# Expert weights of a sparse FFN in six transfers of 2 MiB in place of twelve

## The chip, the cores and the metric

The kernel runs on one core of a Trainium2 chip. The metric is the device time of one execution in microseconds (us); lower is better. Two kernels are compared by the median of their runs.

## The reference

One decoder layer on 256 tokens of 1024 features, in float32. Two attention mixers (stick-breaking and MoBA, eight heads each) share one input projection; their gated sum goes through `w_out` into the residual `h`. Then comes a sparse FFN with 32 experts, of which each token takes the best four:

```
xt = rmsnorm(h); logits = xt @ w_router + b_router
gates = softmax over the top 4 logits, 0 elsewhere          # 256 x 32
for each expert e:
    hgu  = xt @ w_gate_up[e] + b_gate_up[e]                 # 1024 -> 2 x 1024
    gate = min(hgu[:, :1024], 7); up = clip(hgu[:, 1024:], -7, 7)
    y    = ((up + 1) * gate * sigmoid(1.702 * gate)) @ w_down[e] + b_down[e]
    acc += gates[:, e] * y
out = rmsnorm_final(h + acc)
```

An expert's weights are 8 MiB (`w_gate_up[e]`, 1024 rows of 8 KiB) and 4 MiB (`w_down[e]`, 1024 rows of 4 KiB), so the 32 experts read 384 MiB.

## The kernel before

**Stages.** The mixers take the first part of the run, the routing (norm, router logits, top 4, ranks of the tokens within each expert) a short middle part, and a loop over the 32 experts the rest. In the loop an expert works on 64 slots of tokens. SyncE issues the weight transfers, TensorE does the products, VectorE and ScalarE the work between them. Each engine runs its own program in order; semaphores join them.

**The ring.** `ring` holds one expert's weights: 12 slots of 1 MiB (8 KiB on each of 128 partitions). Slots 0 to 7 hold the eight blocks of 128 contraction rows of `w_gate_up[e]`, slots 8 to 11 two blocks of `w_down[e]` each. SyncE (`load_slot`, L308 and L313) fills a slot for the next expert as soon as TensorE has counted it used (`slot_used`), and TensorE waits for a slot's landing (`slot_in[s]`) before its first product from it. Before the loop the same memory holds the projection weights, and the first expert's slots are loaded as these fall free.

**One expert on TensorE**, in order: the bias (L978); blocks 0 and 1 of the gate and up product (L984); the scatter of the expert before (L958) and two transposes of its gates (L994); blocks 2 to 4; the gather of the next expert's tokens (L949, 48 small bf16 products); blocks 5 to 7. Then TensorE waits while VectorE and ScalarE form `h_t` (L754, L755, L545, L758, L760), transposes `h_t` in four pieces of 128 columns (L1001, where the piece is the operand that the array loads), waits for ScalarE's copy to `hT` (L547), and multiplies by `w_down` (L1010). A float32 product is two MATMUL records in the trace, a transpose one.

**Which row is where.** Partition p of gate-up block k holds contraction row 128k + p. The token matrix is kept as three bfloat16 pieces whose sum is the float32 value (`pieces`, made by ScalarE at L522, L527 and L535 with VectorE's differences at L674 and L694 between them); the gather takes columns 128k to 128k + 127 of a piece for block k, so that its result `xeT[:, k, :]` has the same rows on its partitions. VectorE's `take` (L723) applies the norm's gains from `gcol`. In the same way the transposes of `h_t` take 128 neighbouring columns each:

```
tp(bank[6][:, c * P:(c + 1) * P], h_t[:, c * P:(c + 1) * P], ident[:, :])
```

ScalarE issues some small late loads early on (L445 to L448, all counted in `late_in`), ahead of its evacuations of the projection's results (L466); VectorE waits for six of them before it splits the expert biases (L609 to L615).

Of the kernel before, what the change touches and what calls it, by code (L numbers as in the profile page):

```python
# [23 lines left out]
P = 128  # L24
# [22 lines left out]
def hybrid_layer(nc, x, norm_mix_g, w_in, w_proj_sb, w_proj_moba, w_out, rel_bias, norm_ffn_g,  # L47
# [14 lines left out]
    RING = 12  # L62
    SLOT = 2 * D
# [29 lines left out]
    with ctx:  # L93
        def sb(name, shape, dt=F32):
            return ctx.enter_context(nc.sbuf_tensor(name, shape, dt))

        def sem(name):
# [33 lines left out]
        gcol = sb("gcol", [P, 2 * KD])  # L131
        stat = sb("stat", [P, 64])
# [23 lines left out]
                  .rearrange("p (t d) -> p t d", t=NT) for i in range(3)]  # L156
        gate_t = gates[:, 0, 0:CH]
# [16 lines left out]
        def chunk_w(c):  # L174
            u = PLACE[c]
            return ring[:, 2 * u:2 * u + 2, :].rearrange("p a b -> p (a b)").rearrange("p (k n) -> p k n", k=KD)

        def flat(u0, u1):
            return ring[:, 2 * u0:2 * u1, :].rearrange("p a b -> p (a b)")
# [96 lines left out]
        def _(sp):  # L276
# [24 lines left out]
            gu = w_gate_up[0].rearrange("e (k p) n -> e k p n", p=P)  # L301
            dn = w_down[0].rearrange("e (k c p) n -> e k p c n", p=P, c=2)

            def load_slot(e, s):

                if s < KD:
                    src = gu[e, s] if isinstance(e, int) else gu[bass.ds(e, 1), s].rearrange("o p n -> p (o n)")
                    sp.dma_start(ring[:, s, :], src).then_inc(slot_in[s], 16)  # L308
                else:
                    dst = ring[:, s, :].rearrange("p (c n) -> p c n", c=2)  # L310
                    src = (dn[e, s - KD] if isinstance(e, int)
                           else dn[bass.ds(e, 1), s - KD].rearrange("o p c n -> p (o c) n"))
                    sp.dma_start(dst, src).then_inc(slot_in[s], 16)  # L313


            for s in (4, 5, 6, 7):
                if s == 4:
                    sp.wait_ge(unit_ps, LAST_UNIT[9] + 1)
                load_slot(0, s)
            sp.wait_ge(out_ps, 8)  # L320
            for s in (8, 9, 10, 11):
                load_slot(0, s)
            sp.wait_ge(out_ps, 12)
            for s in (0, 1, 2, 3):
                load_slot(0, s)
# [87 lines left out]
        def _(act):  # L413
# [32 lines left out]
            act.dma_start(router_w[:, :, :], w_router[0].rearrange("(k p) e -> p k e", p=P)).then_inc(late_in, 16)  # L446
            act.dma_start(b_rout[:, :], b_router[0].rearrange("(e o) -> e o", o=1)).then_inc(late_in, 16)
# [74 lines left out]
            nc.scalar.activation(pieces[0], scaled[:, :, :], ACT.Copy).then_inc(piece_rd, 1)  # L522
            act.wait_ge(logit_ps, 1)
            act.wait_ge(late_in, 16 * 7)
            nc.scalar.activation(logitT, bank[0][0:E, 0:T], ACT.Identity, bias=b_rout[:, 0:1]).then_inc(logit_rd, 1)
            act.wait_ge(piece_d, 2)
            nc.scalar.activation(pieces[1], res2, ACT.Copy).then_inc(piece_rd, 1)  # L527
# [7 lines left out]
            nc.scalar.activation(pieces[2], res2, ACT.Copy).then_inc(piece_rd, 1)  # L535
# [28 lines left out]
        def _(dve):  # L564
# [42 lines left out]
            dve.wait_ge(late_in, 16 * 6)  # L607
# [66 lines left out]
            V.tensor_tensor(res2, scaled[:, :, :], pieces[0], ALU.subtract).then_inc(piece_d, 1)  # L674
# [19 lines left out]
            V.tensor_tensor(res2, res2, pieces[1], ALU.subtract).then_inc(piece_d, 1)  # L694
# [27 lines left out]
            def take(bank7):  # L722
                return V.tensor_tensor(xeT, bank7.rearrange("p (k s) -> p k s", k=KD),  # L723
                                       gcol[:, KD:2 * KD].rearrange("p (k o) -> p k o", o=1)
                                       .to_broadcast([P, KD, SLOTS]), ALU.mult)

            def experts(done, r):
# [13 lines left out]
                with dve.Fori(0, E) as e:  # L741
# [11 lines left out]
                    dve.wait_ge(slot_used, (e + done) * RING + KD)  # L753
# [29 lines left out]
        def _(pe):  # L783
# [133 lines left out]
            pe.wait_ge(late_in, 16 * 7)  # L917
# [44 lines left out]
            def experts(done, r):  # L962
# [10 lines left out]
                with pe.Fori(0, E) as e:  # L973
# [6 lines left out]
                    for k in range(KD):  # L980
                        pe.wait_ge(slot_in[k], e * 16 + (done * 16 + 16))
                        for i in range(2):
                            for c in range(2):
                                ins = mm(bank[4 + i][SLOTS * c:SLOTS * (c + 1), :], xeT[:, k, :],  # L984
                                         ring[:, k, i * D + c * CH:i * D + (c + 1) * CH], start=False,
                                         stop=k == KD - 1)
                        ins.then_inc(slot_used, 1)
# [12 lines left out]
                    for c in range(4):  # L1000
                        ins = tp(bank[6][:, c * P:(c + 1) * P], h_t[:, c * P:(c + 1) * P], ident[:, :])  # L1001
                    ins.then_inc(hT_ps, 1)
                    pe.wait_ge(hT_rd, e + (done + 1))
                    for s in range(4):
                        pe.wait_ge(slot_in[KD + s], e * 16 + (done * 16 + 16))
                        for j in range(2):
                            k = 2 * s + j
                            rows = hT[:, k % 4, SLOTS * (k // 4):SLOTS * (k // 4) + SLOTS]
                            for c in range(2):
                                ins = mm(bank[6][SLOTS * c:SLOTS * (c + 1), :], rows,  # L1010
                                         ring[:, KD + s, j * D + c * CH:j * D + (c + 1) * CH], start=k == 0,
                                         stop=k == KD - 1)
                        ins.then_inc(slot_used, 1)
# [27 lines left out]
```

## Time and profile before

| | |
|---|---|
| median of 3 runs | 1309.89 us (1307.11 to 1310.67) |
| profiled execution, span of the program's own instructions | 1304.8 us |
| what lies around the span, against the median | 5.1 us |
| TensorE busy (matmuls) | 1151.2 us, 88% of the span |
| weight loads on TensorE / VectorE / ScalarE busy | 472.1 / 207.3 / 210.2 us |
| read from HBM | 435.74 MB |
| DMA, mean over the span | 335 GB/s |

The profiled execution is known by its span, from its first to its last instruction; a run's time has a little more around it. Busy times of engines overlap. The chain in the page follows the work that ended last back from the end, at each step to what released it, so its shares add up to the span. "PEld" is TensorE's loading of the operand that stays in the array, which can run beside the product before it. The granted clock (PEclk) is TensorE's, as a share of 2.4 GHz.

### The profile page before, as it was taken

To read this page: it belongs to the slowest core of one execution; us is meant where nothing else is said; L and a number is where in the kernel's file an instruction comes from. 1 tells how busy PE (TensorE), PEld (TensorE's weight loads), DVE (VectorE), ACT (ScalarE), POOL (GpSimd) and SP (SyncE) were. 2 spreads that over 40 slices of the span, in tenths; PEclk is the share of its full clock that TensorE was granted. 3 is DMA by queue.
4 is the path that set the end of the run, shared out by engine and by line. 5 is a ranking of instruction groups with operands and counts; after the bars stand their busy time and mean duration, and the time that the engine had idled before them with its cause. 6 is when DMAs were issued, how large, how long until landed. Compare 5 with 4: busy or idle time off the path is not lost.

```text
span 1304.8 us, 15767 instructions
## 1 busy us (share of the span) xinstructions
PE 1151.2 (88%) x6100; PEld 472.1 (36%) x6100; DVE 207.3 (16%) x424; ACT 210.2 (16%) x356; POOL 18.6 (1%) x68
## 2 busy tenths in 40 slices
PE   7999999878888888888888888888888888888884
PEld 6675444433333333333333333333333333333331
DVE  1301222231111111111111111111111111111112
ACT  2363230211111111111111111111111111111111
POOL 1010000000000000000000000000000000000000
PEclk9999999979899989999998999899989998999897
DMA  9913324339999999999999999999999999999970
GB/s 336 354 65 129 128 85 160 147 113 386 399 399 397 398 401 393 395 405 401 396 400 395 393 395 395 409 397 387 399 402 397 396 403 403 405 394 399 401 308 33
DMA packets 86624, 437.04 MB, mean 335 GB/s; under 512 B 7704, under 2 KB 7760, under 8 KB 53744
## 3 DMA queue, kind: packets, MB, share of 16 engines
q1 hardware_dynamic: 84880, 434.19, 83.8%
q10 hardware_dynamic: 1424, 1.57, 0.5%
q0 software_dynamic: 304, 1.06, 0.2%
q8 instruction: 10, 0.16, 0.1%
q14 instruction: 6, 0.05, 0.0%
HBM read 435.74 MB, written 1.06 MB: 335 GB/s over the span
## 4 chain that ended last, share of the span: by engine, by line
PE 88%; DVE 7%; ACT 4%; issue 1%; DMA 0%; DVEq 0%; SPq 0%; ACTq 0%
PE bank L984 35%; PE bank L1010 22%; PE bank L818 6%; PE bank L958 5%; PE bank L815 4%; PE bank L949 4%; PE bank L901 2%; PE bank L912 2%; DVE gates L758 2%; DVE gates L760 2%; DVE gates L754 2%; PE bank L1001 2%; ACT gates L545 2%; ACT gates L547 1%; PE bank L978 1%
## 5 line engine op out<-in xcount | busy, mean ns | idle before, releaser
L984 PE MATMUL bank<-ring,gates 128*64 128x512 f32 x2048 | 460.1, 596 | 0.0
L1010 PE MATMUL bank<-ring,gates 128*64 128x512 f32 x1024 | 286.9, 724 | 22.0 <-ACT gates L547 22.0
L984 PEld LDWEIGHTS bank<-ring,gates 128*64 128x64 f32 x2048 | 140.9, 137 | 252.1 <-issue 244.9
L754 DVE TENSOR_SCALAR gates<-bank 128x512 f32<-128x512 f32 x32 | 22.1, 691 | 862.0 <-PE bank L984 862.0
L1010 PEld LDWEIGHTS bank<-ring,gates 128*64 128x64 f32 x1024 | 84.0, 166 | 205.3 <-issue 174.7
L1001 PE MATMUL bank<-ident,gates 128*128 128x128 f32 x128 | 21.1, 289 | 95.9 <-DVE gates L760 95.9
L818 PE MATMUL bank<-ring,colsT 128*128 128x512 f32 x192 | 85.0, 596 | 0.0
L545 ACT ACTIVATE gates<-gates 128x512 f32<-128x512 f32 x32 | 20.1, 629 | 398.7 <-DVE gates L754 398.7
L958 PE MATMUL bank<-gates,scatter_w 64*128 64x512 f32 x264 | 65.6, 615 | 0.7 <-ACT gates L550 0.7
L550 ACT ACTIVATE gates<-bank 128x512 f32<-128x512 f32 x32 | 19.1, 597 | 290.2 <-PE bank L1010 290.2
L949 PEld LDWEIGHTS bank<-onehot,qkT 128*128 128x128 bf16 x1584 | 49.1, 99 | 28.7 <-issue 26.0
L815 PE MATMUL bank<-colsT,ring 128*128 128x256 f32 x256 | 58.6, 387 | 0.0
L1001 PEld LDWEIGHTS bank<-ident,gates 128*128 128x128 f32 x128 | 13.4, 140 | 123.2 <-issue 123.2
L949 PE MATMUL bank<-onehot,qkT 128*128 128x64 bf16 x1584 | 53.1, 195 | 2.3 <-ACT qkT L535 2.3
L815 PEld LDWEIGHTS bank<-colsT,ring 128*128 128x128 f32 x256 | 48.7, 193 | 7.4
L818 PEld LDWEIGHTS bank<-ring,colsT 128*128 128x128 f32 x192 | 35.7, 190 | 43.4 <-issue 43.3
L540 ACT ACT_TABLE_LOAD x32 | 41.1, 1283 | 0.6
L958 PEld LDWEIGHTS bank<-gates,scatter_w 64*128 64x128 f32 x264 | 22.7, 186 | 43.1 <-issue 41.5
L542 ACT ACTIVATE scatter_w<-bank 128x256 f32<-128x256 f32 x32 | 12.3, 383 | 137.9 <-PE bank L994 137.9
L547 ACT ACTIVATE gates<-bank 128x512 f32<-128x512 f32 x32 | 19.1, 597 | 73.4 <-PE bank L1001 73.4
L901 PE MATMUL bank<-ring,yT 128*128 128x512 f32 x64 | 27.7, 594 | 0.0
L912 PE MATMUL bank<-ring,colsT 128*128 128x512 f32 x64 | 27.6, 592 | 0.0
(168 smaller groups left out, 501.2 us busy)
## 6 DMA issues: line engine op xcount, KB each, us to landing
ring<-in_w_gate_up_dram SPq DMA_DIRECT2D x256, 1024.0 KB, 9.0
ring<-in_w_down_dram SPq DMA_DIRECT2D x128, 1024.0 KB, 7.1
ring<-in_w_in_dram SPq DMA_DIRECT2D x10, 2048.0 KB, 18.9
ring<-in_w_out_dram SPq DMA_DIRECT2D x1, 4096.0 KB, 13.7
ring<-in_w_proj_sb_dram SPq DMA_DIRECT2D x1, 2048.0 KB, 7.6
ring<-in_w_proj_moba_dram SPq DMA_DIRECT2D x1, 2048.0 KB, 13.4
resid<-in_x_dram SPq DMA_DIRECT2D x2, 512.0 KB, 3.7
bias<-u_scratch POOLq DMA_DIRECT2D x1, 1024.0 KB, 12.6
```

The source lines that it names most:

```text
L540: nc.scalar.activation(stat[:, 61:62], stat[:, 6:7], ACT.Sigmoid)
L545: nc.scalar.activation(sig_t, gate_t, ACT.Sigmoid, scale=SWIGLU_ALPHA).then_inc(sig_rd, 1)
L754: V.tensor_scalar(gate_t, bank[4][:, :], SWIGLU_LIMIT, None, ALU.min).then_inc(gate_rd, 1)
L815: ins = mm(bank[u % 2][:, 0:T], w[:, k, j * P:(j + 1) * P], colsT[:, k, :], start=k == 0, stop=k == KD - 1)
L818: ins = mm(bank[u % 2][:, :], colsT[:, k, j * P:(j + 1) * P], w[:, k, :], start=k == 0, stop=k == KD - 1)
L901: ins = mm(bank[n % 4][:, :], yT[:, 4 * m + k, t * P:(t + 1) * P], w[:, k, c * CH:(c + 1) * CH], start=k == 0, stop=k == 3)
L912: ins = mm(bank[2 * t + c][:, :], colsT[:, k, t * P:(t + 1) * P], wo_sb[:, k, c * CH:(c + 1) * CH], start=k == 0, stop=k == KD - 1)
L949: ins = mm(bank[7][:, k * SLOTS:(k + 1) * SLOTS], pieces[i][:, t, k * P:(k + 1) * P], onehot[:, t, :], start=n == 0, stop=n == 3 * NT - 1)
L958: ins = mm(bank[2 * t + c][:, :], scatter_w[r, t, :], y_t[r, :], start=False, stop=True, skip_group_check=True)
L984: ins = mm(bank[4 + i][SLOTS * c:SLOTS * (c + 1), :], xeT[:, k, :], ring[:, k, i * D + c * CH:i * D + (c + 1) * CH], start=False, stop=k = ...
L1001: ins = tp(bank[6][:, c * P:(c + 1) * P], h_t[:, c * P:(c + 1) * P], ident[:, :])
L1010: ins = mm(bank[6][SLOTS * c:SLOTS * (c + 1), :], rows, ring[:, KD + s, j * D + c * CH:j * D + (c + 1) * CH], start=k == 0, stop=k == KD - 1)
```

## The change

The ring has 6 slots of 2 MiB (16 KiB on each partition) in place of 12 of 1 MiB, and each slot is one transfer. Partition p of gate-up slot s now holds rows 256s + 2p and 256s + 2p + 1, which lie next to each other in HBM, and partition p of a down slot holds four neighbouring rows. For the products to stay right, three things follow the new order of rows: the bfloat16 pieces are stored with even and odd columns of each 256 apart (`piece_rows`, `by_rows`), the gains come in that order in a tile `gslot` of their own, loaded by one more small DMA from ScalarE's queue, and the transposes of `h_t` take every fourth column. TensorE waits for a slot, and counts it used, once for two gate-up blocks and once for four down blocks.

```diff
-    RING = 12
-    SLOT = 2 * D
+    RING = 6
+    GU = 4
+    SLOT = 4 * D
...
+        piece_rows = [p.rearrange("p t (s r q) -> p (t s) q r", r=2, q=P) for p in pieces]
+
+        def by_rows(t):
+            return t.rearrange("p t (s q r) -> p (t s) q r", q=P, r=2)
...
-            gu = w_gate_up[0].rearrange("e (k p) n -> e k p n", p=P)
-            dn = w_down[0].rearrange("e (k c p) n -> e k p c n", p=P, c=2)
+            gu = w_gate_up[0].rearrange("e (s p r) n -> e s p (r n)", p=P, r=2)
+            dn = w_down[0].rearrange("e (s p r) n -> e s p (r n)", p=P, r=4)
...
+                sp.dma_start(ring[:, s, :], piece).then_inc(slot_in[s], 16)
...
+                act.dma_start(gslot[:, :, :], norm_ffn_g[0].rearrange("(s p r) -> p s r", p=P, r=2)
+                              ).then_inc(late_in, 16)
...
-            nc.scalar.activation(pieces[0], scaled[:, :, :], ACT.Copy).then_inc(piece_rd, 1)
+            nc.scalar.activation(piece_rows[0], by_rows(scaled[:, :, :]), ACT.Copy).then_inc(piece_rd, 1)
...
-            V.tensor_tensor(res2, scaled[:, :, :], pieces[0], ALU.subtract).then_inc(piece_d, 1)
+            V.tensor_tensor(by_rows(res2), by_rows(scaled[:, :, :]), piece_rows[0], ALU.subtract).then_inc(piece_d, 1)
...
-                                       gcol[:, KD:2 * KD].rearrange("p (k o) -> p k o", o=1)
+                                       gslot[:, :, :].rearrange("p s (r o) -> p (s r) o", o=1)
...
-                        pe.wait_ge(slot_in[k], e * 16 + (done * 16 + 16))
+                        if k % 2 == 0:
+                            pe.wait_ge(slot_in[k // 2], e * 16 + (done * 16 + 16))
...
-                        ins.then_inc(slot_used, 1)
+                        if k % 2 == 1:
+                            ins.then_inc(slot_used, 1)
...
-                        ins = tp(bank[6][:, c * P:(c + 1) * P], h_t[:, c * P:(c + 1) * P], ident[:, :])
+                        ins = tp(bank[6][:, c * P:(c + 1) * P], h_t[:, c::4], ident[:, :])
...
-                    for s in range(4):
-                        pe.wait_ge(slot_in[KD + s], e * 16 + (done * 16 + 16))
-                        for j in range(2):
-                            k = 2 * s + j
+                    for s in range(2):
+                        pe.wait_ge(slot_in[GU + s], e * 16 + (done * 16 + 16))
+                        for j in range(4):
+                            k = 4 * s + j
```

The other two pieces and the second difference are rewritten as the first ones are, the counts of `late_in` go up by one, and the slots of the first expert are loaded in the same order as before.

SyncE's queue before, for the first expert (slots 4 to 7, then 8 to 11, then 0 to 3; the waits are for the projections whose weights held the same memory):

```order
L308 DMA ring<-in_w_gate_up_dram 128x2048 [waits unit_ps]
L308 DMA ring<-in_w_gate_up_dram 128x2048 x3
L313 DMA ring<-in_w_down_dram 128x2x1024 [waits out_ps]
L313 DMA ring<-in_w_down_dram 128x2x1024 x3
L308 DMA ring<-in_w_gate_up_dram 128x2048 [waits out_ps]
```

The same place now:

```order
L316 DMA ring<-in_w_gate_up_dram 128x4096 [waits unit_ps]
L316 DMA ring<-in_w_gate_up_dram 128x4096
L316 DMA ring<-in_w_down_dram 128x4096 [waits out_ps]
L316 DMA ring<-in_w_down_dram 128x4096
L316 DMA ring<-in_w_gate_up_dram 128x4096 [waits out_ps]
```

Every transfer stands behind the wait it stood behind before; there are half as many, each twice as long per partition.

TensorE in the loop before, from the gather to the down product (L949 is the gather, L1001 the transposes of `h_t`, L1010 the product with `w_down`):

```order
L949 MATMUL bank<-onehot,qkT 128x64 [waits onehot_rd]
L949 MATMUL bank<-onehot,qkT 128x64 x47
L984 MATMUL bank<-ring,gates 64x512 [waits slot_in5]
L984 MATMUL bank<-ring,gates 64x512 x3
L984 MATMUL bank<-ring,gates 64x512 [waits slot_in6]
L984 MATMUL bank<-ring,gates 64x512 [waits slot_in7]
L1001 MATMUL bank<-ident,gates 128x128 [waits h_rd,gT_rd]
L1001 MATMUL bank<-ident,gates 128x128 x3
L1010 MATMUL bank<-ring,gates 64x512 [waits slot_in8,hT_rd]
L1010 MATMUL bank<-ring,gates 64x512 [waits slot_in9]
```

The same place now:

```order
L955 MATMUL bank<-onehot,qkT 128x64 [waits onehot_rd]
L955 MATMUL bank<-onehot,qkT 128x64 x47
L992 MATMUL bank<-ring,gates 64x512 x4
L992 MATMUL bank<-ring,gates 64x512 [waits slot_in3]
L992 MATMUL bank<-ring,gates 64x512 x7
L1009 MATMUL bank<-ident,gates 128x128 [waits h_rd,gT_rd]
L1009 MATMUL bank<-ident,gates 128x128 x3
L1018 MATMUL bank<-ring,gates 64x512 [waits slot_in4,hT_rd]
L1018 MATMUL bank<-ring,gates 64x512 x7
L1018 MATMUL bank<-ring,gates 64x512 [waits slot_in5]
```

The products are the same in number, shape and order; half of the waits on slots are gone, and the block behind the gather belongs to a slot that was waited for ahead of it.

## Rows read from the trace of the kernel before

**Rows 1.** The page: GB/s in 40 slices, and the chain's shares.

```profile
GB/s 336 354 65 129 128 85 160 147 113 386 399 399 397 398 401 393 395 405 401 396 400 395 393 395 395 409 397 387 399 402 397 396 403 403 405 394 399 401 308 33
PE 88%; DVE 7%; ACT 4%; issue 1%; DMA 0%; DVEq 0%; SPq 0%; ACTq 0%
```

**Rows 2.** Windows: 30 experts together, then four successive experts.

```profile
core 0: us, PE busy (x) PEld busy (x) DVE busy (x) ACT busy (x) POOL busy (x), PEclk, DMA share, GB/s
309.96:1258.00 948.04, 837.50 (x4862) 300.45 (x4860) 126.92 (x240) 110.78 (x180) 6.98 (x30) 0.93 0.99 398
562.72:595.35 32.63, 28.94 (x165) 10.22 (x162) 4.23 (x8) 3.69 (x6) 0.23 (x1) 0.90 1.00 402
595.35:626.71 31.36, 27.68 (x164) 10.00 (x162) 4.23 (x8) 3.69 (x6) 0.23 (x1) 0.95 0.99 396
626.71:658.00 31.29, 27.61 (x164) 9.93 (x162) 4.23 (x8) 3.69 (x6) 0.23 (x1) 0.95 1.00 394
658.00:689.02 31.02, 27.33 (x166) 9.91 (x162) 4.23 (x8) 3.69 (x6) 0.23 (x1) 0.94 1.00 402
```

**Rows 3.** The chain through one expert: start us, us, what.

```profile
626.71 0.43 PE bank L978 x4
627.14 3.43 PE bank L984 x16
...
638.16 1.51 PE bank L949 x48
...
645.02 0.70 DVE gates L754
...
647.97 0.64 PE bank L1001 x4
...
648.63 0.61 ACT gates L547
...
649.28 8.72 PE bank L1010 x32
```

**Rows 4.** Waits of SyncE's queue: us in total, times, longest.

```profile
SPq L308 <- PE bank L984: 441.6, 248, 30.2
```

**Rows 5.** The page's DMA issues: count, KB each, median us to landing.

```profile
ring<-in_w_gate_up_dram SPq DMA_DIRECT2D x256, 1024.0 KB, 9.0
ring<-in_w_in_dram SPq DMA_DIRECT2D x10, 2048.0 KB, 18.9
```

**Rows 6.** Timeline, transposes of one expert: start us, us, ..., idle before.

```profile
616.58 0.42 PEld L1001 LDWEIGHTS bank<-ident,gates 128*128 128x128 f32 x4 [3.85 <-issue]
616.61 0.63 PE L1001 MATMUL bank<-ident,gates 128*128 128x128 f32 x4 [3.00 <-DVE gates L760]
```

**Rows 7.** VectorE's groups by line: busy us, mean ns, idle before.

```profile
L636 DVE TENSOR_REDUCE mx<-att_s 128x1 f32<-128x256 f32 x8 | 3.3, 409 | 0.0
L691 DVE TENSOR_REDUCE sel<-att_a 128x64 f32<-128x256 f32 x1 | 0.6, 586 | 0.0
```

**Rows 8.** Timeline of the routing.

```profile
257.10 1.91 ACT L522 ACTIVATE qkT<-scaled 128x2048 bf16<-128x2048 f32 x1
259.04 2.29 DVE L674 TENSOR_TENSOR values<-scaled,qkT 128x2048 f32<-128x2048 f32 x1 [2.65 <-ACT qkT L522]
...
261.37 1.91 ACT L527 ACTIVATE qkT<-values 128x2048 bf16<-128x2048 f32 x1 [0.78 <-DVE values L674]
...
264.02 2.28 DVE L694 TENSOR_TENSOR values<-values,qkT 128x2048 f32<-128x2048 f32 x1
...
268.97 1.89 ACT L535 ACTIVATE qkT<-values 128x2048 bf16<-128x2048 f32 x1
...
270.92 2.74 PE L949 MATMUL bank<-onehot,qkT 128*128 128x64 bf16 x48 [2.26 <-ACT qkT L535]
```

**Rows 9.** Timeline around the small late loads.

```profile
14.40 1.49 ACTq L447 DMA_DIRECT2D b_rout<-in_b_router_dram  x1
...
20.41 0.38 ACT L466 ACTIVATE qkT<-bank 128x256 f32<-128x256 f32 x1 [3.07 <-PE bank L815]
...
33.96 1.22 DVE L609 CAST bgu<-gates 96x2048 bf16<-96x2048 f32 x1 [20.69 <-DMA gfin<-in_norm_final_g_dram]
...
60.01 0.56 DVE L626 SCALAR_TENSOR_TENSOR att_s<-bank,att_e 128x384 f32<-128x384 f32 x1 [16.44 <-ACT att_e L480]
```

More of the change, by code:

```diff
@@ L175, in chunk_w @@
             u = PLACE[c]
-            return ring[:, 2 * u:2 * u + 2, :].rearrange("p a b -> p (a b)").rearrange("p (k n) -> p k n", k=KD)
+            return ring[:, u, :].rearrange("p (k n) -> p k n", k=KD)
         def flat(u0, u1):
-            return ring[:, 2 * u0:2 * u1, :].rearrange("p a b -> p (a b)")
+            return ring[:, u0:u1, :].rearrange("p a b -> p (a b)")
         wp_sb = flat(4, 5).rearrange("p (k n) -> p k n", k=4)
@@ L299, in _ @@
             sp.dma_start(wo_sb, w_out[0].rearrange("(k p) n -> p k n", p=P)).then_inc(wout_in, 16)
-            gu = w_gate_up[0].rearrange("e (k p) n -> e k p n", p=P)
-            dn = w_down[0].rearrange("e (k c p) n -> e k p c n", p=P, c=2)
+            gu = w_gate_up[0].rearrange("e (s p r) n -> e s p (r n)", p=P, r=2)
+            dn = w_down[0].rearrange("e (s p r) n -> e s p (r n)", p=P, r=4)
             def load_slot(e, s):
[L306 to L317, printed above, removed]
+                src = gu if s < GU else dn
+                q = s if s < GU else s - GU
+                piece = src[e, q] if isinstance(e, int) else src[bass.ds(e, 1), q].rearrange("o p n -> p (o n)")
+                sp.dma_start(ring[:, s, :], piece).then_inc(slot_in[s], 16)
+            for s in (2, 3):
+                if s == 2:
                     sp.wait_ge(unit_ps, LAST_UNIT[9] + 1)
@@ L320, in _ @@
             sp.wait_ge(out_ps, 8)
-            for s in (8, 9, 10, 11):
+            for s in (4, 5):
                 load_slot(0, s)
             sp.wait_ge(out_ps, 12)
-            for s in (0, 1, 2, 3):
+            for s in (0, 1):
                 load_slot(0, s)
@@ L446, in _ @@
             act.dma_start(router_w[:, :, :], w_router[0].rearrange("(k p) e -> p k e", p=P)).then_inc(late_in, 16)
+            with nc.allow_non_contiguous_dma(reason="two gains in a run"):
+                act.dma_start(gslot[:, :, :], norm_ffn_g[0].rearrange("(s p r) -> p s r", p=P, r=2)
+                              ).then_inc(late_in, 16)
             act.dma_start(b_rout[:, :], b_router[0].rearrange("(e o) -> e o", o=1)).then_inc(late_in, 16)
@@ L534, in _ @@
             act.wait_ge(piece_d, 3)
-            nc.scalar.activation(pieces[2], res2, ACT.Copy).then_inc(piece_rd, 1)
+            nc.scalar.activation(piece_rows[2], by_rows(res2), ACT.Copy).then_inc(piece_rd, 1)
             def experts(done):
@@ L693, in _ @@
             dve.wait_ge(piece_rd, 2)
-            V.tensor_tensor(res2, res2, pieces[1], ALU.subtract).then_inc(piece_d, 1)
+            V.tensor_tensor(by_rows(res2), by_rows(res2), piece_rows[1], ALU.subtract).then_inc(piece_d, 1)
             dve.wait_ge(pexp, 2)
@@ L980, in experts @@
                     for k in range(KD):
[L981 removed]
+                        if k % 2 == 0:
+                            pe.wait_ge(slot_in[k // 2], e * 16 + (done * 16 + 16))
                         for i in range(2):
                             for c in range(2):
+                                n0 = (k % 2) * 2 * D + i * D + c * CH
                                 ins = mm(bank[4 + i][SLOTS * c:SLOTS * (c + 1), :], xeT[:, k, :],
[L985 to L987 removed]
+                                         ring[:, k // 2, n0:n0 + CH], start=False, stop=k == KD - 1)
+                        if k % 2 == 1:
+                            ins.then_inc(slot_used, 1)
                         if k == 1:
```

15 lines of the change are left out of this document (8 added, 7 removed).

## The prediction, on record before the run

> **What bounds the kernel now.** I read the chain first, since it says which engine's work adds up to the span: 88% of it is TensorE, and transfers have 0% [rows 1]. The slices of the DMA say the opposite at first sight: from the tenth on they move about 400 GB/s [rows 1], and over 30 experts the DMA engines are 0.99 busy [rows 2]. Two engines at their limit at once would be a coincidence, so the next question is who waits for whom. SyncE waits for TensorE: 248 waits of the gate-up loads for products that free a slot, 441.6 us in all [rows 4]. TensorE never waits for a slot: in the chain through one expert the products follow each other from 626.71 to the end of the last gate-up block at about 645.0, then come VectorE's and ScalarE's steps and the transposes, and from 649.28 the down product [rows 3]. No piece between them is a transfer. So the loop is bound by TensorE's own work and by the 4.3 us between its two products. The rate of 398 GB/s is the demand: 12 MiB, or 12.58 MB, in the 948.04 / 30 = 31.60 us of an expert [rows 2] gives just that.
>
> How far ahead are the transfers? A slot that is freed is needed one expert later. A load lands 9.0 us after its issue at the median [rows 5], and the expert takes 31.0 us or more [rows 2], less the 1.7 us that its own block takes (3.43 / 2 [rows 3]): about 20 us early.
>
> The experts are not equal: 32.63, 31.36, 31.29, 31.02 us [rows 2], and the long one has the lowest granted clock, 0.90. TensorE falls to the lower of its levels (1.2 of 2.4 GHz) after the pause between the products, and how much of the down product runs there differs: that product took 8.72 us in the expert of 31.29 [rows 3]. Long ones come once in four.
>
> **The change, part by part.**
>
> *Six transfers for twelve.* Nothing in TensorE's chain waits for a transfer, so a faster one shortens nothing. What it costs if the cover thins out: a slot of 2 MiB is now free only after its second block (or fourth down block), and needed a period minus that stretch later. The longest stretch is two blocks with the gather between, 3.43 + 1.51 = 4.9 us [rows 3]; the least time to the need is 31.0 - 4.9 = 26.1 us. Its landing is bounded from above by twice 9.0 = 18.0 us, or by the 18.9 us of the 2 MiB loads of the projection [rows 5]. At least 7 us stay. Cost 0.
>
> *Half of the slot waits and counts on TensorE.* They pass without a gap in the chain [rows 3], so leaving them out gains 0. VectorE and ScalarE wait for the same last products as before.
>
> *One more small load on ScalarE's queue.* Its issue is bounded by 0 and by the longest of its neighbours, 1.49 us, and ScalarE then idles 3.07 us for TensorE ahead of the second evacuation [rows 9]: covered. The last small load lands later by that much or a little more; VectorE's bias split that waits for it begins at 33.96 and is followed by 16.44 us of waiting [rows 9]. Cost 0. Without these covers it would be 1 to 2 us, once.
>
> *The bfloat16 pieces in the new order.* The elements are as many as before, but one operand of each of five operations jumps between two stretches, one element here, one there. L522, L674, L694 and L535 lie on the path to the first gather, which waits for L535; L527 ends at 263.28 and is waited for from 264.02 at the earliest, so it has 0.74 us of cover [rows 8]. No row has such an access on ScalarE. On VectorE the nearest is a reduction that reads with long steps: 586 ns for 256 elements against 409 for the reduction of 256 neighbouring ones [rows 7], 0.69 ns an element more (some of it may be the 64 results that it writes). For 2048 elements that is 1.42 us. Bounds: from below 0, as a faster access than to neighbours is excluded; from above 1.42 us on all five, 4 x 1.42 + (1.42 - 0.74) = 6.4 us. I take VectorE's two, which the row is nearest to, and nothing for ScalarE's: **+2.8 us**, once.
>
> *Transposes of every fourth column.* This is the term that counts 32 times. The operand that is loaded into the array now steps by 16 bytes. No row of TensorE shows a step. Before, four loads lie in 0.42 us and four transposes in 0.63 [rows 6]: three of the loads run beside the transpose before them, the first has no cover. Bounds for one load: 0, and VectorE's 0.69 ns x 128 = 0.09 us. Bounds for an expert: 0, and four times 0.09 = 0.36 us, all uncovered. Whether a load slower by 0.09 still fits beside a transpose, the rows can't tell. I take the first load at 0.09 and the other three as covered: 32 x 0.09 = **+2.8 us**; the bounds are 0 and 11.4 us.
>
> The Trainium skill, in "Advanced Engine Details and Errata", section "SBUF Cachelines", says that SBUF has lines of 16 bytes, that two accesses to a line are needed for full speed, and that an access to another line each time is penalised. A step of four float32 is such an access, so the rule speaks against this change, and no row here shows it on TensorE. By the rule the transposes go towards the upper bound, +11.4 us in place of +2.8, and the sum to 1324.1; by the rows it stays open, and I keep the first load alone.
>
> *What the clock adds.* A later start of the down product shifts it against the clock's fall. The rows bound this without a model: if the long expert never came, eight of them would save 32.63 - 31.22 = 1.41 us each, 11.3 us in all; if all 32 were long, 24 would lose 1.41, 33.8 us [rows 2]. I take 0: the pattern holds. I think a delay more likely to bring more long ones than fewer, since the long one is the expert in which the down product meets the low clock for longest.
>
> **Sum.** 0 + 0 + 0 + 2.8 + 2.8 = +5.6 us on the profiled execution's span of 1304.8, so 1310.4; with the 5.1 us that lie between it and the median of the runs shown, 1309.89 + 5.6 = 1315.5, rounded to **1315 us**, 0.4% slower. A difference of 0.3%, 3.9 us, is about what a measurement of this kernel tells from none.
>
> **Rivals.**
>
> 1. *The new order costs nothing*: steps are as fast as neighbours on all engines, and the larger transfers are hidden as above. For it speaks that 409 to 586 ns may be the reduction's 64 results and that the first load's cost is only argued; against it the one row with a step. Time: 1309.9, with up to 2.8 us if only the routing pays: same.
>
> 2. *The clock's pattern turns worse*: all four loads are exposed (0.36 us an expert, 11.4 us), or long experts come once in three. Then of 32 experts 10.7 are long in place of 8, +3.8 us, besides the delay itself. Together +8 to +18 us with the routing: 1318 to 1328. It decides from the point at which one load outlasts the transpose beside it.
>
> 3. *Faster, by the same clock*: the shift takes the down product out of the long low stretch. From three long experts fewer (4.2 us) this beats the noise; all eight gone give 1309.9 - 11.3 = 1298.6. Against it: nothing in the change makes the transposes end earlier.
>
> 4. *The transfers become the bound*: the 16 KiB runs move more slowly than now. Demand is 398 GB/s [rows 2]; at the 354 GB/s of the second slice, where the projection's weights come in, 12.58 MB take 35.5 us, 3.9 us an expert more, or some 100 us after the cover is used up: about 1410. For it speaks only the DMA's 0.99; against it that longer runs should not be slower than shorter ones, and slices of up to 409 GB/s [rows 1].
>
> The Trainium skill, in "DMA: Bandwidth & Descriptors", section "Rules for kernel authors", asks for at least 1 MiB per DMA, and the table under "Bandwidth" has 16 MiB ahead of 1 MiB, 425 against 341 GB/s. By that rule alone the loop's loads would be quicker with 2 MiB; with the transfers 20 us early it changes no term of the sum, and the trace has 394 to 402 GB/s with 1 MiB already, as they queue behind each other.
>
> **How the numbers follow.** My forecast, +3 to +8 us with the pattern kept: 0.39. No cost, within 3 us: 0.34. The worse pattern: 0.17. Faster: 0.07. Transfers bound: 0.03. Of the forecast, 0.07 ends below 3.9 us and counts as same. So slower has 0.32 + 0.17 + 0.03 = 0.52, same 0.34 + 0.07 = 0.41, faster 0.07. The range goes from 1306, just at the edge of same, to 1326, which takes in most of the worse pattern; outside it lie most of the faster case, the transfers and the tail of the pattern, about 0.15.
>
> **What would show it.** Transfers: the ring's loads are half as many, each lands in 10 to 18 us, and still no wait of TensorE ends with a DMA; the DMA's busy share falls below 0.99 if longer runs cost less. Transposes: the group of four in the timeline takes 0.63 us (nothing), 0.7 (the first load alone) or up to 1.0 (all four). Routing: L674's successor takes 2.29 or about 3.7 us, and L522's 1.91 or more. Clock: the sequence of four expert lengths and the granted clock of each. I am wrong if the loop's mean moves from 31.60 us with the transposes unchanged, if a transfer ends a wait of TensorE, or if ScalarE's strided writes cost more than all the rest.

## The result and the profile after

The changed kernel takes **1341.43 us** (median, 1338.17 to 1343.07) against 1308.5 us (1306.81 to 1310.67): a ratio of 1.025, 95% interval 1.023 to 1.0271. It is slower, as forecast, but by 33 us in place of 5, and outside the range. The profiled execution's span is 1340.0 us against 1304.8, and the 35.2 us between them are what has to be found.

The page of the changed kernel first, the lines that answer to [rows 1, 5].

```profile
GB/s 333 339 63 126 126 128 127 126 0 260 381 402 403 386 402 404 385 403 403 385 403 402 385 402 403 385 402 395 376 392 385 403 402 387 402 403 385 403 322 32
PE 86%; DVE 6%; ACT 5%; issue 1%; ACTq 1%; DMA 0%; DVEq 0%; SPq 0%
...
ring<-in_w_gate_up_dram SPq DMA_DIRECT2D x128, 2048.0 KB, 9.3
```

The transfers did what was asked of them: half as many, each of 2 MiB landing in 9.3 us where 1 MiB took 9.0 (10 to 18 were expected), and the chain still gives DMA 0%. What is new is a slice with 0 GB/s, the ninth (268 to 302 us): that is the routing. Its timeline, to be read against [rows 8] (start us, us, engine, line):

```profile
257.67 9.24 ACT L528 ACTIVATE qkT<-scaled 128x2048 bf16<-128x2048 f32 x1
266.94 2.29 DVE L680 TENSOR_TENSOR values<-scaled,qkT 128x2048 f32<-128x2048 f32 x1 [9.97 <-ACT qkT L528]
269.27 9.23 ACT L533 ACTIVATE qkT<-values 128x2048 bf16<-128x2048 f32 x1 [2.18 <-DVE values L680]
278.54 2.29 DVE L700 TENSOR_TENSOR values<-values,qkT 128x2048 f32<-128x2048 f32 x1 [6.51 <-ACT qkT L533]
283.49 9.21 ACT L541 ACTIVATE qkT<-values 128x2048 bf16<-128x2048 f32 x1
292.76 2.48 PE L955 MATMUL bank<-onehot,qkT 128*128 128x64 bf16 x43 [9.58 <-ACT qkT L541]
```

Each of ScalarE's three copies takes 9.2 us where it took 1.9; VectorE's two differences take 2.29 us as before. The first gather begins at 292.76 in place of 270.92, 21.84 us later. Next comes the product with `b_down` (L977, L971 before). Windows from its start to that of the first expert, first of the changed kernel:

```profile
core 0: us, PE busy (x), PEclk, DMA share, GB/s
295.50:302.55 7.05, 7.05 (x9) 0.50 0.00 1
```

and of the kernel before:

```profile
273.66:277.34 3.68, 3.68 (x9) 0.96 0.01 2
```

The same product at the lower level of the clock: 3.4 us more. This cannot be put down to the change. The kernel with a fifth transpose, further down, runs the program of before up to its first expert, and its first gather begins at 270.93 us against 270.92. In it the product takes as long as in the changed kernel (busy us, mean ns, where the kernel before has 3.8 and 615):

```profile
L971 PE MATMUL bank<-bias,yT 32*128 32x512 f32 x8 | 7.2, 1076 | 0.0
```

Most runs of the kernel before take 1309.9 to 1311.3 us, a few 1306.7 to 1307.1, and with the 1.7 us that a run takes beyond its span (1341.71 against 1340.0) the profiled execution of 1304.8 us is one of the few. So the 5.1 us that the table of before puts around the span hold this product's 3.4 us too, and against most runs of before (1310.43, the median of 19) the change costs 31.0 us. That the product is what sets the few apart is read from traces of different kernels; no kernel was traced with it at both levels.

In the loop, 30 experts together and three in a row, against [rows 2]:

```profile
core 0: us, PE busy (x) PEld busy (x) DVE busy (x) ACT busy (x) POOL busy (x), PEclk, DMA share, GB/s
336.06:1291.77 955.71, 845.15 (x4863) 306.17 (x4861) 126.90 (x240) 110.78 (x180) 6.98 (x30) 0.93 0.95 395
431.61:464.35 32.74, 29.05 (x164) 10.37 (x162) 4.23 (x8) 3.69 (x6) 0.23 (x1) 0.90 0.92 383
464.35:495.80 31.45, 27.77 (x164) 10.15 (x162) 4.23 (x8) 3.69 (x6) 0.23 (x1) 0.95 0.96 401
495.80:527.18 31.38, 27.70 (x164) 10.11 (x162) 4.23 (x8) 3.69 (x6) 0.23 (x1) 0.95 0.96 400
```

The long expert, the one at 0.90, now comes once in three, and the mean is 955.71 / 30 = 31.86 us against 31.60. The DMA's busy share falls from 0.99 to 0.95 at nearly the same rate: the longer runs do cost the engines less, which nobody waits for. The transposes of one expert, against [rows 6]:

```profile
421.65 0.56 PEld L1009 LDWEIGHTS bank<-ident,gates 128*128 128x128 f32 x4 [3.85 <-issue]
421.68 0.72 PE L1009 MATMUL bank<-ident,gates 128*128 128x128 f32 x4 [3.00 <-DVE gates L766]
```

0.72 us for the group in place of 0.63. Last the start, against [rows 9] (ACTq is ScalarE's own issuing of DMAs):

```profile
14.55 1.46 ACTq L451 DMA_DIRECT2D gslot<-in_norm_ffn_g_dram  x1
16.04 4.52 ACTq L453 DMA_DIRECT2D b_rout<-in_b_router_dram  x1
20.59 0.47 ACTq L454 DMA_DIRECT2D gfin<-in_norm_final_g_dram  x1
21.10 0.66 ACT L472 ACTIVATE qkT<-bank 128x256 f32<-128x256 f32 x2 [7.57 <-issue]
...
21.63 5.63 PE L821 MATMUL bank<-colsT,ring 128*128 128x256 f32 x25 [1.66 <-ACT qkT L472]
```

The new load's own issue takes 1.46 us, but the issue behind it takes 4.52 where it took 1.49, so ScalarE comes late to its first evacuation (21.10, where it was at 16.96) and TensorE idles 1.66 us at 21.63.

**The sum of the span's difference.** Up to the first gather 21.84 (0.57 of it left from the start: L528 begins at 257.67, L522 at 257.10), the `b_down` product 3.4, so that the loop begins 25.2 us later (302.55 against 277.34). Then the loop: 30 experts 955.71 - 948.04 = 7.7, the first and the last 2.3. Together 35.2. Of these, 4.3 are not the change's: the product's 3.4 and 0.9 of the first expert, which takes 33.51 us here against 32.62, but also 33.47 in the kernel with the costly reorderings undone, further down, whose loop is as fast as before and whose product ran at the lower level as well. What is left is 30.9 us, as the medians have it.

### The profile page after: what moved, and what is told of

It reads as the page before. It is cut to its first block, busy times and chain, and to the rows that moved or that the text cites. A ratio compares the mean times of both kernels' runs of the same rounds, so it can differ in the third digit from the quotient of the medians.

```text
span 1340.0 us, 15018 instructions
## 1 busy us (share of the span) xinstructions
PE 1164.3 (87%) x6100; PEld 478.6 (36%) x6100; DVE 207.4 (15%) x424; ACT 231.3 (17%) x356; POOL 18.6 (1%) x68
## 4 chain that ended last, share of the span: by engine, by line
PE 86%; DVE 6%; ACT 5%; issue 1%; ACTq 1%; DMA 0%; DVEq 0%; SPq 0%
PE bank L992 34%; PE bank L1018 22%; PE bank L824 6%; PE bank L964 5%; PE bank L955 4%; PE bank L821 4%; PE bank L907 2%; PE bank L918 2%; PE bank L1009 2%; DVE gates L764 2%; DVE gates L766 2%; DVE gates L760 2%; ACT gates L551 2%; ACT gates L553 1%; PE bank L984 1%
## 5 line engine op out<-in xcount | busy, mean ns | idle before, releaser
L992 PE MATMUL bank<-ring,gates 128*64 128x512 f32 x2048 | 460.7, 597 | 0.0
L1018 PE MATMUL bank<-ring,gates 128*64 128x512 f32 x1024 | 294.4, 740 | 22.0 <-ACT gates L553 22.0
L1009 PEld LDWEIGHTS bank<-ident,gates 128*128 128x128 f32 x128 | 17.9, 209 | 123.2 <-issue 123.2
L548 ACT ACTIVATE scatter_w<-bank 128x256 f32<-128x256 f32 x32 | 12.3, 383 | 141.8 <-PE bank L1002 141.8
```

What stands on the lines that cost most here:

```text
L1009: ins = tp(bank[6][:, c * P:(c + 1) * P], h_t[:, c::4], ident[:, :])
L1018: ins = mm(bank[6][SLOTS * c:SLOTS * (c + 1), :], rows, ring[:, GU + s, j * D + c * CH:j * D + (c + 1) * CH], start=k == 0, stop=k == KD - 1)
```

## The experiments

The theory at this point: (A) ScalarE's writes, in which consecutive elements land 128 elements apart, cost some 21 us, the transposes with their effect on the clock about 10, the small load 1 to 2, the longer transfers nothing. The rival (B): something in the 2 MiB slots costs time too, since their release is coarser and the pattern of the experts changed.

**Two parts undone, one at a time.** In the first kernel ScalarE writes runs of neighbours and reads every second float32 instead.

```diff
-            nc.scalar.activation(piece_rows[0], by_rows(scaled[:, :, :]), ACT.Copy).then_inc(piece_rd, 1)
+            nc.scalar.activation(piece_runs[0], by_runs(scaled[:, :, :]), ACT.Copy).then_inc(piece_rd, 1)
```

> The changed kernel with one thing undone: ScalarE makes the three bfloat16 pieces in an order in which it writes neighbours and reads every second float32 (8 bytes apart), where the changed kernel writes to two stretches in turn. Theory A (the jumping write is what costs): each of the three operations returns from 9.2 us to about 1.9, all three lie on the path, so 21 to 22 us go, and a further 3 to 4 us as the product with b_down behind them meets the high clock again: about 1317 us. Rival B (any rearranged access on ScalarE costs, the reading too): the three stay well above 1.9 us, and the time stays above 1330.

Measured: 1319.55 us (1317.92 to 1320.85), 1.0071 of before [1.005, 1.0092]: 21.9 us below the changed kernel. One of its copies in the timeline, and its loop in a window:

```profile
264.50 2.03 ACT L537 ACTIVATE qkT<-values 128x2048 bf16<-128x2048 f32 x1 [0.34 <-DVE values L684]
```

```profile
313.99:1269.57 955.58, 845.01 (x4864) 306.04 (x4861) 127.06 (x240) 110.81 (x180) 7.02 (x30) 0.93 0.95 395
```

2.03 us for a copy, and a loop as slow as the changed kernel's. The product with `b_down` ran mostly at the higher level (4.03 us, from 277.02 to 281.05), as expected; that the time is not lower still lies ahead of the copies, the first of which begins at 260.12 us, 2.45 later than in the changed kernel. Both have the small load in the same place.

In the second kernel the down rows keep their old order, so that the transposes read neighbours; ScalarE's writes stay as changed.

```diff
-            dn = w_down[0].rearrange("e (s p r) n -> e s p (r n)", p=P, r=4)
+            dn = w_down[0].rearrange("e (s j p) n -> e s p j n", p=P, j=4)
...
-                        ins = tp(bank[6][:, c * P:(c + 1) * P], h_t[:, c::4], ident[:, :])
+                        ins = tp(bank[6][:, c * P:(c + 1) * P], h_t[:, c * P:(c + 1) * P], ident[:, :])
```

> The changed kernel with the down weights in the old row order (four runs of 4 KiB on a partition, still two transfers of 2 MiB), so that the transposes of h_t take neighbouring columns again. Theory A (the stepping load delays the down product by 0.09 us an expert, and the clock answers with a long expert in three instead of one in four): the group of four transposes returns from 0.73 to 0.64 us, the pattern to four, the mean expert from 31.86 to 31.58 us, and the time falls by 9 to 10 us to about 1332. Rival B (the pattern of three comes from the transfers or from where the loop starts against the clock): the pattern and the time stay, within 4 us of 1341.

Measured: 1331.58 us (1331.33 to 1332.35), 1.0163 [1.0144, 1.0182]. Its windows:

```profile
336.10:1283.80 947.70, 837.13 (x4862) 300.52 (x4860) 127.06 (x240) 110.81 (x180) 7.02 (x30) 0.93 0.97 398
...
336.10:367.11 31.01, 27.32 (x164) 9.91 (x162) 4.24 (x8) 3.69 (x6) 0.23 (x1) 0.94 0.98 403
367.11:399.74 32.63, 28.95 (x165) 10.23 (x162) 4.24 (x8) 3.69 (x6) 0.23 (x1) 0.90 0.96 386
399.74:431.10 31.36, 27.67 (x164) 9.99 (x162) 4.24 (x8) 3.69 (x6) 0.23 (x1) 0.95 0.98 401
431.10:462.40 31.30, 27.61 (x164) 9.95 (x162) 4.23 (x8) 3.69 (x6) 0.23 (x1) 0.95 0.99 405
```

The pattern of four is back, and with it the loop of before (948.04 [rows 2]). So the loop's loss belongs to the down rows' new order and the head's to ScalarE's writes. The edit also gives up the 16 KiB runs of the down rows; the fifth transpose below brings the same loss without any such run, so that the stepped transposes are enough to explain it.

**The costly reorderings undone, and the slots alone.** The third kernel joins the two edits and issues the small load last; gate-up still comes in 16 KiB runs. The fourth keeps all rows in the old order and only has six transfers of 2 MiB; its edit for gate-up:

```diff
-            gu = w_gate_up[0].rearrange("e (s p r) n -> e s p (r n)", p=P, r=2)
+            gu = w_gate_up[0].rearrange("e (s j p) n -> e s p j n", p=P, j=2)
```

> The changed kernel with ScalarE's writes and the down rows undone as in the two others, and the small load of the gains put behind the others on ScalarE's queue: what stays is six transfers of 2 MiB, gate-up in 16 KiB runs with its rows reordered. Theory A (all of the loss is access patterns and the small load; the transfers are hidden): 1307 to 1312 us, the same as before. Rival B (the larger slots themselves cost): 4 us or more above before. Rival C (they gain something that the losses covered): below 1304.

> The kernel before with six transfers of 2 MiB and nothing else: no row is reordered, runs stay 8 and 4 KiB, waits on slots are as few as in the changed kernel. Theory A: the same as before within 0.3%, and no wait of TensorE ends with a transfer. Rival B: the coarser slots make loads late or the missing waits speed TensorE up, a change of 4 us or more.

Measured: 1310.26 us, 0.9994 [0.9984, 1.0004], and 1310.81 us, 1.0002 [0.9991, 1.0014], where one of ten runs took 6391 us and moves nothing in the median. Theory B falls: neither the 2 MiB slots nor gate-up's 16 KiB runs are worth anything here, up or down.

**The accesses by themselves.** The kernel before with extra copies and transposes whose results nobody uses.

```diff
+            copy(half, flat_in)
+            copy(spare, flat_in)
+            copy(runs_of(half, 2), steps_of(flat_in, 2))
+            copy(runs_of(spare, 2), steps_of(flat_in, 2))
+            copy(steps_of(half, 2), runs_of(flat_in, 2))
+            copy(half.rearrange("p (q r) -> p r q", r=2), flat_in.rearrange("p (r q) -> p r q", r=2))
+            copy(half.rearrange("p (q r) -> p r q", r=16), flat_in.rearrange("p (r q) -> p r q", r=16))
```

> The kernel before with extra instructions that compute nothing the output needs: seven copies on ScalarE of 2048 elements per partition (to bfloat16 and to fp32 contiguous, to both with consecutive elements 128 apart, from a read with consecutive elements 128 apart, to bfloat16 with a step of 2 and of 16 elements), two on VectorE (contiguous, and with consecutive elements 128 apart), and transposes whose load reads columns 1, 2, 3, 4 and 8 elements apart, 24 of each. If the 9.2 us came from writing consecutive elements far apart, the copies that jump in the write take about 9 us and the one that jumps in the read about 2; if it came from the short inner loop of two elements, the reading copy takes about 9 us too. If the slower load of every fourth column comes from the step in bytes, it grows from step 1 to step 8; if any step costs the same, steps 2 to 8 take alike.

The seven copies in this order, one window each (us, ACT busy):

```profile
core 0: us, ACT busy (x), PEclk, DMA share, GB/s
257.12:259.04 1.92, 1.90 (x1) 1.00 1.00 418
259.06:261.00 1.94, 1.92 (x1) 1.00 0.64 262
261.01:270.25 9.24, 9.22 (x1) 0.61 0.00 2
270.26:274.02 3.76, 3.75 (x1) 0.50 0.00 0
274.04:276.41 2.37, 2.35 (x1) 0.50 0.00 0
276.43:278.92 2.49, 2.47 (x1) 0.50 0.00 0
278.93:287.70 8.77, 8.76 (x1) 0.50 0.00 0
```

The jump in the write costs 9.22 us in bfloat16 and 3.75 in float32; the same jump in the read costs 2.35, so the inner loop of two is not to blame. A bfloat16 write that steps by 2 elements takes 2.47, by 16 elements 8.76: it is far jumps of 2-byte writes that are slow. (The busy sums hold ScalarE alone, as VectorE's contiguous and jumping casts, 1.22 and 5.30 us, ran beside the first three.) The loads of the transposes, with steps of 3, 4, 8, 1 and 2 float32 (min/median/max ns):

```profile
L966 PEld LDWEIGHTS bank<-ident,scaled x8: 193/198/212, 293.6 to 294.5; 128*128 128x128 f32 x8
L966 PEld LDWEIGHTS bank<-ident,scaled x9: 199/209/210, 294.5 to 295.4; 128*128 128x128 f32 x9
L966 PEld LDWEIGHTS bank<-ident,scaled x9: 191/193/209, 295.4 to 296.3; 128*128 128x128 f32 x9
L966 PEld LDWEIGHTS bank<-ident,scaled x9: 139/140/193, 296.3 to 297.2; 128*128 128x128 f32 x9
L966 PEld LDWEIGHTS bank<-ident,scaled x8: 139/208/209, 297.2 to 298.0; 128*128 128x128 f32 x8
```

140 ns for neighbours and 193 to 209 for any step: the price does not grow with it. A smaller step would have saved nothing. (The kernel ran once, in 1343.02 us; only its single instructions count here.)

**Is it the step or the delay that turns the clock's pattern?** The kernel before, with one transpose too many.

```diff
-                    for c in range(4):
+                    for c in (0, 0, 1, 2, 3):
```

> The kernel before with a fifth transpose per expert, of the first columns once more, so that the pause is about 0.11 us longer with no stepped read anywhere. If the pattern of the granted clock depends on the length of the pause (or of the period) itself: every third expert becomes the long one, as with the stepped loads, 1316 to 1320 us. If it is the stepped load that does it: the pattern of four stays and the time grows by 32 x 0.11 = 3.5 us, 1313 us.

Measured: 1319.71 us (1319.02 to 1320.42), 1.0071 [1.0054, 1.0088].

```profile
314.79:1270.33 955.54, 844.95 (x4893) 304.80 (x4890) 126.98 (x240) 110.83 (x180) 7.03 (x30) 0.93 0.98 395
377.53:410.27 32.74, 29.05 (x167) 10.31 (x165) 4.23 (x8) 3.69 (x6) 0.23 (x1) 0.90 0.99 397
410.27:441.73 31.46, 27.77 (x166) 10.09 (x164) 4.23 (x8) 3.69 (x6) 0.23 (x1) 0.95 0.98 395
441.73:473.05 31.32, 27.64 (x166) 10.06 (x164) 4.23 (x8) 3.69 (x6) 0.23 (x1) 0.95 0.98 394
```

The same pattern of three with no stepped read anywhere, and the same loop to 0.2 us. A delay of 0.1 us between the products is enough: of the 7.5 us over 30 experts (955.54 against 948.04 [rows 2]) about 3 are the delay itself, the rest comes with the new pattern of the clock.

**The reorder on VectorE.** VectorE's jumping reads cost nothing in the routing, so here it takes every fourth column in its last operation on `h_t`, and the transposes read neighbours; ScalarE writes runs, and the small load is last.

```diff
-                    V.scalar_tensor_tensor(out=h_t, in0=up_t, scalar=1.0, in1=sig_t, op0=ALU.add, op1=ALU.mult
-                                           ).then_inc(h_rd, 1)
+                    V.scalar_tensor_tensor(out=h_t.rearrange("p (c q) -> p c q", c=4),
+                                           in0=up_t.rearrange("p (q c) -> p c q", c=4), scalar=1.0,
+                                           in1=sig_t.rearrange("p (q c) -> p c q", c=4),
+                                           op0=ALU.add, op1=ALU.mult).then_inc(h_rd, 1)
```

> The changed kernel with each reordering moved to where it should cost nothing: ScalarE writes runs, the small load comes last, VectorE reorders h; all weights still come in 16 KiB runs, and the gather stands where it stood. If the reorderings' prices were the whole loss and the longer runs are worth nothing while the loop is bound by TensorE: the same as the kernel before, 1308 to 1312 us, with the pattern of four back (32.6, 31.4, 31.3, 31.0). If fewer and longer packets are worth something of their own: below 1305 us. If the longer slots or the transfers disturb the clock by themselves: 1316 us or more.

Measured: 1331.29 us (1327.93 to 1331.85), 1.0159 [1.0142, 1.0176]. The number is where the third outcome put it, the cause is another. The operation in the groups by line (busy us, mean ns, idle before), and the loop in a window:

```profile
L770 DVE SCALAR_TENSOR_TENSOR gates<-gates 128x512 f32<-128x512 f32 x32 | 33.9, 1060 | 1.1
```

```profile
312.54:1279.39 966.85, 845.20 (x4863) 302.97 (x4860) 138.04 (x240) 110.77 (x180) 6.98 (x30) 0.92 0.94 390
```

1060 ns in place of 691: 0.37 us in the pause where the transposes had cost 0.09, and the clock asks for its share again: most experts now take 33.0 and 31.7 us in turn. The loop loses 18.8 us over 30 experts, 11 of them the operation. The head of this kernel begins its loop at 277.87, against 277.34, so with runs on ScalarE and the small load last the start and the routing cost about half a microsecond.

**Where the longer runs pay.** If the loop is bound by TensorE, work should be moved into its one wait. The gather (1.51 us [rows 3]) stands ahead of the pause, in which TensorE idles 3.00 us [rows 6]; it moves into it. The first kernel here is the one before with that move alone, the second has gate-up in 16 KiB runs besides, the third all weights (the changed kernel with ScalarE's runs and the small load last, transposes of every fourth column).

```diff
-                        if k == 4:
-                            gather(e + (base + 2))
+                    gather(e + (base + 2))
                     pe.wait_ge(gT_rd, e + (base + 2))
                     pe.wait_ge(h_rd, e + (done + 1))
```

The two theories of these three expectations are new ones, on what bounds the loop once the gather has moved.

> The kernel before, with the gather's eight multiplications of the expert after next moved from the middle of the gate-up product into the pause between the gate-up and the down product, where TensorE waits about 3 us of each expert for VectorE. Theory A (the loop is bound by TensorE and by its one pause, as in the kernel before): the gather's 1.5 us leaves the busy part and lies in the pause, so 32 x 1.5 = 48 us fewer, about 1262 us, and waits for slots stay out. Theory B (the transfers are only just behind: 12 MiB per expert as 64 runs of 4 and 8 KiB per partition need about 31.3 us by the packets' median times): the loop stops at about 31.3 us per expert and new waits for slots take the rest, about 1300 us.

> The same move, on the kernel whose gate-up weights alone come in 16 KiB runs, two 2 MiB... that is four transfers of 2 MiB, with all three reorderings undone. Theory A: as the kernel without the runs, about 1262 us. Theory B: with gate-up in 16 KiB runs the transfers need about 29.7 us per expert by the packets' median times, so the runs gain what the move alone could not, about 1255 us, 40 us less than the kernel that has only the move.

> The same move, on the changed kernel with the ScalarE writes in runs and the small load last, so that all weights come in 16 KiB runs and the transposes read every fourth column. Theory A: the kernel with runs for gate-up alone plus 0.09 us per group of transposes, about 3 to 12 us slower than that. Theory B: the transfers need about 29.3 us per expert, so it is as fast as or up to 10 us faster than that one, and the worth of the change shows only here.

Measured: 1243.63 us (0.9488 [0.9472, 0.9503]), 1239.20 us (0.9457 [0.9441, 0.9473]) and **1226.89 us** (1226.13 to 1227.66; 0.9361 [0.9345, 0.9376]), the best of all. The first: its waits of TensorE on transfers (us in total, times, longest), and 30 experts in two windows, the first twelve and the other eighteen:

```profile
PE bank L984 <- DMA ring<-in_w_gate_up_dram: 19.1, 43, 0.6
```

```profile
310.90:655.57 344.67, 318.51 (x1946) 118.33 (x1944) 50.77 (x96) 44.32 (x72) 6.67 (x12) 0.98 1.02 417
655.57:1197.76 542.19, 485.34 (x2919) 173.30 (x2917) 76.16 (x144) 66.48 (x108) 10.00 (x18) 0.98 1.02 418
```

The second:

```profile
307.56:1190.86 883.30, 802.65 (x4863) 293.21 (x4861) 126.90 (x240) 110.79 (x180) 16.68 (x30) 0.97 1.01 422
```

The third:

```profile
PE bank L996 <- DMA ring<-in_w_gate_up_dram: 1.0, 2, 0.6
```

```profile
312.36:1180.10 867.74, 801.66 (x4863) 301.22 (x4861) 126.91 (x240) 110.81 (x180) 16.66 (x30) 0.97 1.01 428
```

The move gave more than theory A's 48 us, because the idle time in the pause fell from 3.0 to 1.5 us and the granted clock rose from 0.93 to 0.98. The DMA engines move 418, 422 and 428 GB/s with the three layouts, so 12.58 MB take 30.1, 29.8 and 29.4 us of an expert.

In the first kernel the transfers become the bound, as theory B had it, but late: the first twelve experts take 344.67 / 12 = 28.7 us each, and no product of theirs waits for a transfer; the eighteen behind them take 542.19 / 18 = 30.1 us, the transfers' own pace, and all 43 waits come from there on. That the transfers' lead from before is what lasts twelve experts is a reading; nothing was varied to test it. In the second kernel the waits come to 14.2 us. In the third they are almost gone, 1.0 us: its loop takes 867.74 / 30 = 28.9 us an expert, less than the transfers need, and ends as they begin to hold it up. So the 16 KiB runs are worth 2.4% of rate, and 16.7 us from the first to the third, but only here.

The sizes were off in all three expectations. In the trace of the kernel before, packets of 4 and 8 KiB take 159 and 312 ns at the median, and each of the 16 DMA engines moves 64 of each for an expert (a partition gets 8 of each). That makes 30.1 us, the pace that was measured, and not 31.3. The second kernel gained 4.4 us over the first in place of 40, and the third 12.3 over the second in place of up to 10.

One more, the third with VectorE's reorder in place of the transposes':

> The fastest kernel so far (all weights in 16 KiB runs, ScalarE writing runs, the small load last, the gather in the pause) with the reorder of h's columns taken off the transposes and put on VectorE's last operation on h, which now reads every fourth column and writes in order, so that the transposes read neighbours again. If VectorE reads with steps at no cost and the transposes' load is the whole of the price: the pause falls from 4.41 to 4.31 us, 32 x 0.1 = 3 us, 1224 us, less what the transfers hold back at the end. If the stepped read costs VectorE as much as the second operand cost elsewhere (about 0.35 us per operation): 32 x 0.25 = 8 us slower, 1235 us.

Measured: 1241.13 us (1240.33 to 1242.02), 0.947 [0.9455, 0.9486], 14 us slower than the third kernel, more than either outcome named: 1059 ns again, 0.27 us more pause in each expert (8.6 us), the rest low clock (0.96 against 0.97, and 19 of 30 experts long in place of 14). No wait of TensorE in this loop ends with a transfer.

## Why the prediction was wrong, step by step

- **What bounds the kernel; transfers and slot waits at 0**: right. No wait of TensorE in the changed kernel's loop ends with a transfer, and the slots alone are the same as before within 0.2%. But two engines near their limit at once, which the prediction calls a coincidence, is what the loop nearly had: it asked for 398 GB/s, and the same transfers gave 418 where they were the bound. The fourth rival was far off: longer runs move faster, 428 GB/s.
- **The bfloat16 pieces, +2.8 us: the step that failed.** It took VectorE's two operations at 1.42 us and ScalarE's three at nothing, with 1.42 us as bound for each. The runs show it the other way round: VectorE 0, ScalarE 7.3 us each, 21.3 on the path. The bound was no bound. It came from reads of float32 on another engine, and what costs on ScalarE is writing 2-byte elements far apart; the row that was "nearest" said nothing of that. The text did name it as a way to be wrong, but without a price. The direction of the forecast, slower, was right, but half of its 5.6 us rested on VectorE's two operations, which cost nothing.
- **One more small load, covered: wrong, and small.** Its own issue took 1.46 us, within the bound, but the issue behind it 4.52. The cover of 3.07 us is ahead of the second evacuation, and the delay hit the first. 1.7 us at the start, of which 0.57 is left at the routing; in the first experiment's trace, with the load in the same place, 3.0 us are left there, and in three traces that start as the kernel before does the first copy begins at 256.26 to 257.11 us, so this size is only roughly known. Why the next issue waited was not tried by itself; that the load goes in 512 runs of 8 bytes is what sets it apart from its neighbours, and with it last the issue of `b_rout` took 1.51 us again.
- **Transposes, first load alone, 0.09 us an expert**: right in size, 0.72 against 0.63 us, 2.9 us in all. All four loads are slower, 212 ns at the median against 141; the first shows in full, 0.06 us, and each later one adds 0.01. The Trainium skill, in "Advanced Engine Details and Errata", section "SBUF Cachelines", has a penalty when each access goes to another line of 16 bytes and none with two accesses to a line. The measured loads agree for steps of 4 and 8 (209 and 193 ns), and not for a step of 2, which has two float32 in each line and still takes 208 ns. The upper bound of four exposed loads, 0.36 us, was not reached.
- **The clock, 0: wrong.** The second rival had the mechanism, the long expert once in three, with a chance of 0.17. Its condition was misplaced: 0.36 us of exposed loads were not needed, the 0.09 that the forecast itself contained was enough, as the fifth transpose shows. The delay and the clock together cost about 9.1 us in the loop (7.7 over 30 experts and 1.4 over the first and the last; 9.1 in the kernel with the fifth transpose), where 2.8 stood.
- **The `b_down` product at the lower clock, 3.4 us between the two traces**: not a term of the change, as its length differs between kernels that run the same program up to it. The fastest kernel's product ran at 0.50 too (7.12 us). What decides its level was not tried.

Put right, the terms are 21.3 + 0.6 + 9.1 = 31.0 us, of which the prediction had 5.6.

## What to carry to other kernels

Before a transfer is made faster, look which engine the loop waits for; here the longer runs were worth nothing until TensorE's idle pause was filled, and then 16.7 us. A reorder of rows can cost whichever engine must jump: let ScalarE jump in its reads and write neighbours, and price a jump from a row of the same engine, direction and element size, or keep its bound open. A pause in TensorE's work costs twice, once itself and once in the clock behind it, so that 0.1 us more per expert took 9 us of 1310 and moving 1.5 us of work into the pause gave back 67.

## What the runs showed of the hardware

- ScalarE, 2048 elements per partition: 1.9 us for neighbours, 2.35 for reads that jump 512 bytes, 3.75 for float32 writes that jump as many, 9.2 for bfloat16 writes that jump 256 bytes.
- TensorE's load of a 128x128 float32 operand: 140 ns for neighbours, 193 to 209 for steps of 2, 3, 4 and 8.
- VectorE's `scalar_tensor_tensor` with both operands read every fourth float32: 1060 ns in place of 691; its differences, whose bfloat16 operand jumped 256 bytes, took 2.29 us as before.
- The same weights at 418, 422 and 428 GB/s with 4 and 8 KiB runs, 16 KiB for two thirds of the bytes, and 16 KiB throughout.
